# A new order of the side work in the seven-product projection and in the MLA attention of a decoder layer

**Trace summary.** The page is one execution under the profiler, slowest core; times in us unless marked ns, Lnnn a source line. Parts: engine busy times, 40 slices in busy tenths (PEclk is TensorE's granted clock), DMA queues, the critical chain, the costliest instruction groups (busy, mean ns, idle before and its releaser), DMA issues.

```text
span 1429.9 us, 19077 instructions
## 1 busy us (share of the span) xinstructions
PE 1417.8 (99%) x7030; PEld 1193.4 (83%) x7030; DVE 1038.2 (73%) x1481; ACT 680.0 (48%) x1101; POOL 158.7 (11%) x164
## 2 busy tenths in 40 slices
PE   8999999999999999999999999999999999999998
PEld 7999888878788888878888888888888888888887
DVE  6797556646866658849737788888777787688886
ACT  6344456646455542246412555555555555534332
POOL 2002511112270122113000000000000000000000
PEclk9999999999999999999999999999999999999999
DMA  7023111240211223357632122222222223890222
GB/s 271 1 73 122 42 55 53 64 141 30 61 53 39 74 83 89 83 186 245 228 128 83 50 89 89 89 89 74 89 88 69 80 88 120 312 387 20 96 75 80
DMA packets 130965, 149.80 MB, mean 105 GB/s; under 512 B 11386, under 2 KB 95789, under 8 KB 130605
## 3 DMA queue, kind: packets, MB, share of 16 engines
q1 hardware_dynamic: 130688, 148.54, 31.5%
q10 hardware_dynamic: 189, 0.08, 0.0%
HBM read 111.70 MB, written 36.31 MB: 104 GB/s over the span
## 4 chain that ended last, share of the span: by engine, by line
PE 94%; DVE 3%; ACT 1%; issue 1%; DMA 1%; POOL 0%; SPq 0%; ACTq 0%; DVEq 0%
PE ps L2466 29%; PE ps L926 17%; PE ps L2773 5%; PE ps L2775 5%; PE ps L2774 5%; PE ps L2864 4%; PE ps L1115 3%; PE ps L3346 2%; PE ps L3344 2%; PE ps L3345 2%; PE ps L428 2%; PE ps L1094 2%; PE ps L429 2%; PE ps L430 2%; PE ps L1770 2%; PE ps L469 2%
## 5 line engine op out<-in xcount | busy, mean ns | idle before, releaser
L2466 PE MATMUL ps<-split_arena 128*128 128x512 f32 x1320 | 306.8, 389 | 0.0
L2466 PEld LDWEIGHTS ps<-split_arena 128*128 128x128 f32 x1320 | 247.5, 188 | 51.5 <-issue 0.3
L926 PE MATMUL ps<-split_arena 128*128 128x512 f32 x1152 | 289.3, 399 | 0.6 <-ACT plain_arena L961 0.5
L926 PEld LDWEIGHTS ps<-split_arena 128*128 128x128 f32 x1152 | 208.8, 188 | 40.9 <-issue 1.3
L2649 ACT ACTIVATE down_ops<-down_all 128x1024 fp32r<-128x1024 f32 x77 | 81.6, 1062 | 115.5 <-PE ps L2775 115.4
L2668 DVE TENSOR_TENSOR down_ops<-down_all,down_ops 128x1024 fp32r<-128x1024 f32 x77 | 94.0, 1222 | 46.3 <-ACT down_ops L2649 46.1
L2466 PE MATMUL ps<-up_b,split_arena 128*128 128x512 f32 x528 | 126.5, 389 | 0.0
L2773 PE MATMUL ps<-down_ops 128*128 128x512 f32 x308 | 119.9, 389 | 0.5 <-DVE down_ops L2668 0.5
L2775 PE MATMUL ps<-down_ops 128*128 128x512 f32 x308 | 119.8, 389 | 0.0
L2774 PE MATMUL ps<-down_ops 128*128 128x512 f32 x308 | 119.8, 389 | 0.0
L2466 PEld LDWEIGHTS ps<-up_b,split_arena 128*128 128x128 f32 x528 | 99.1, 188 | 20.6
(11 more groups left out here) (441 smaller groups left out, 2643.8 us busy)
## 6 DMA issues: line engine op xcount, KB each, us to landing
plain_arena<-in_w_in SPq DMA_DIRECT2D x24, 512.0 KB, 3.9
scr_gate<-plain_arena SPq DMA_DIRECT2D x48, 256.0 KB, 2.0
plain_arena<-scr_gate SPq DMA_DIRECT2D x24, 512.0 KB, 4.4
plain_arena<-in_w_up SPq DMA_DIRECT2D x22, 512.0 KB, 5.1
up_raw<-in_w_up SPq DMA_DIRECT2D x22, 512.0 KB, 4.7
scr_act<-plain_arena SPq DMA_DIRECT2D x22, 512.0 KB, 2.6
down_all<-scr_act SPq DMA_DIRECT2D x18, 512.0 KB, 9.8
down_all<-in_w_down SPq DMA_DIRECT2D x18, 512.0 KB, 10.7
```

Of the source, the lines that this page charges most:

```text
L926: mm = nc.tensor.matmul(m.ps[:, self.banks[half], :], w[:, k, :], src[:, k, h * BANK:(h + 1) * BANK], start=(j == 0), stop=(j == self.PER_ ...
L2466: mm = nc.tensor.matmul(o, self.w[j][w][:, k, :], self.h[j][k][h], start=(j in self.OPENS and k == 0 and n == 0), stop=(k == self.HK - 1 a ...
```

**Starting point.**

- time, median of 3: 1431.42 us (1431.31 to 1431.7)
- the profiled execution: its own time, its span: 1431.7 us, 1429.9 us
- PE busy: 1417.8 us (99%)
- DVE, ACT, POOL busy: 1038.2, 680.0, 158.7 us (73%, 48%, 11%)
- chain that ended last, by engine: PE 94%, DVE 3%, ACT 1%, issue 1%, DMA 1%
- granted TensorE clock: 1.000
- projection matmuls of the seven jobs (L467 to L469): 57.8 to 122 us
- MLA attention, first transposes (L1080): 360.5 us

**Computes.**

```python
def mixer_block(h, cos, sin, w_in, ...):
    proj = h @ w_in
    c_q, c_kv, k_r, fq, fk, fv, f_logit, u, gate_logits = jnp.split(proj, split_points, axis=-1)
    q = jnp.einsum('bsr,rhd->bshd', rms_norm(c_q, q_lat_norm_g), w_uq)
    kv = jnp.einsum('bsr,rhd->bshd', rms_norm(c_kv, kv_lat_norm_g), w_ukv)
    k_nope, v_mla = kv[..., :MLA_NOPE_DIM], kv[..., MLA_NOPE_DIM:]
    k_mla = jnp.concatenate([k_nope, k_rope], axis=-1)
    q_mla = apply_rope_tail(rms_norm(q, mla_q_norm_g), cos, sin)
    k_mla = apply_rope_tail(rms_norm(k_mla, mla_k_norm_g), cos, sin)
    o_mla = causal_block_attention(q_mla, k_mla, v_mla).reshape(bsz, seq, MLA_WIDTH)
...
    o_fox = causal_block_attention(q_fox, k_fox, v_fox, cum_log_f).reshape(bsz, seq, FOX_WIDTH)
    o_s5 = s5_branch(u, ...)
    branches = jnp.stack([o_mla, o_fox, o_s5], axis=2)
    gates = jax.nn.sigmoid(gate_logits.reshape(bsz, seq, N_BRANCHES, D_MODEL))
    projected = jnp.einsum('bsnw,nwd->bsnd', branches, w_branch)
    return jnp.einsum('bsnd,bsnd->bsd', gates, projected) @ w_out
```

**Change tried.** In the projection, the first four lat_squares of ScalarE go between the copies of job 7 instead of ahead of them, and the last one between the copies of job 5. On VectorE split_b(4) goes ahead of lat_scales(0), split_b(5) from the middle of fourth_sum to ahead of it, split_b(6) ahead of the sixth low part, and the last block of job 5 ahead of the splits of the next weights. In the MLA attention the scaling and rotation of head 1 lie at the end of steps 0, 1, 2 and 4, where three were at the end of 0, 2 and 2 and the last ahead of the maximum in step 4; the move of the tables goes from step 5 to step 4. The 32 small loads of the S5 C matrices are all issued ahead of the gate units instead of eight in each of four units, and one gate split of GpSimd waits for the third normalisation instead of the second.

```diff
@@ scalar, pair()
             split_b(3)
-            for t in range(4):
-                lat_squares(t)
             p7 = copy_block(7, 1, 1)
             for t in range(4):
                 next(p7)
+                lat_squares(t)
             split_b(4)
...
             for t in range(4):
                 next(p5)
-                if t < 3:
-                    lat_squares(4 + t)
+                lat_squares(4 + t)
             split(1, 0), split(1, 1)
-            lat_squares(7)
@@ vector, fourth_sum() and pair()
             step(V.tensor_tensor(z, f32(s_hi[1]), f32(s_lo[1]), ALU.add))
-            split_b(5)
             step(V.tensor_tensor(z, a12[0], z, ALU.subtract))
...
             lat_means(0)
+            split_b(4)
             lat_scales(0)
-            split_b(4)
...
+            split_b(5)
             fourth_sum()
             for t in range(4):
                 add_block(4, 1, 0, t, 6)
+            split_b(6)
             sum_low(1, 6, whole, s_sum[1])
-            split_b(6)
-            for t in range(3):
+            for t in range(4):
                 add_block(5, 1, 1, t, 5)
             split(1, 0), split(1, 1)
-            add_block(5, 1, 1, 3, 5)
@@ MLA attention, vector
-    LATER = {0: ((1, 1, 0),), 2: ((1, 1, 1), (1, 0, 0)), 4: ((1, 0, 1),)}
-    FIRST_IN_STEP = 4
-    MOVED = 5
+    LATER = {0: (1, 1, 0), 1: (1, 1, 1), 2: (1, 0, 0), 4: (1, 0, 1)}
+    MOVED = 4
@@ MLA, sync
-        for unit in range(MLA_ATT - 1):
-            fill.load(sp)
-            fill.store(sp, 0)
-            if unit < 4:
-                i, g = divmod(unit, 2)
-                vj = m.ins[("s5_c_re", "s5_c_im")[i]][0].rearrange("(j g) h p -> g j h p", g=2)
+        for i, v in enumerate((m.ins["s5_c_re"], m.ins["s5_c_im"])):
+            vj = v[0].rearrange("(j g) h p -> g j h p", g=2)
+            for g in range(2):
                 for j in range(GR // 2):
                     sp.dma_start(m.s5_c[i][j * GC:(j + 1) * GC, g * ST:(g + 1) * ST], vj[g, j]).then_inc(m.s5_c_in, 16)
-            fill.store(sp, 1)
+        fill.sync(sp, MLA_ATT - 1)
@@ MLA, gpsimd
-        pool.wait_ge(att.normed, 2)
+        pool.wait_ge(att.normed, 3)
         fill.gpsimd(pool, 1)
```

More of the change, by code:

```diff
@@ L1300, in vector @@
                     self.split_lo(dve, f)
-            if self.later:
-                self.later(dve, s, True)
             if s + 2 < ATT_STEPS and i != 6:
@@ L1314, in vector @@
             if self.later:
-                self.later(dve, s, False)
+                self.later(dve, s)
         g = ATT_STEPS // 4 - 1
@@ L1600, in later_head, with later @@
             pool.wait_ge(late_rows, 2 * (h - 2) + 2 - which)
-    def later(dve, s, first):
-        if s == MOVED and not first:
+    def later(dve, s):
+        if s not in LATER:
+            return
+        h, which, turned = LATER[s]
+        if turned:
+            rope(which, h, slice(0, TT), kept_rope[:, 0], kept_rope[:, 1], [kept_tmp[:, i] for i in range(2)]).then_inc(rows, 1)
+        else:
+            dve.wait_ge(rstd_done, 3)
+            scale(which, h, None)
+        if s == MOVED:
             for i in range(2):
                 nc.vector.tensor_copy(moved[i], kept_rope[:, i]).then_inc(tables_moved, 1)
[L1606 to L1613, removed]
     fill = m.gate_fill
```

**Estimate beforehand.** The prediction took TensorE, 99% busy, to bound the kernel. It added 2.5 us for the seven jobs, 1.0 us for the MLA attention and 0 for the small loads to 1431.4: 1434.9 us, range 1431.3 to 1437.4.

**Outcome.** Slower: a run takes 0.62% more time than it did.

The changed kernel took 1440.31 us against 1431.4 us (medians): ratio 1.0062, 95% interval 1.0049 to 1.0076, so 8.9 us slower. Its profiled execution took 1440.18 us, with a span of 1438.3 us against 1429.9 us.

A forecast was written before the change was run, and what follows sets the result against it.

The forecast's parts named there:

- What bounds the kernel: Whole kernel: TensorE, 99% busy, bounds it, so the change can gain almost nothing.
- The seven jobs of the projection: Seven-product part: VectorE idles 4.2 us more, its last product ends at 115.8 us, and TensorE stands 2.5 us.
- the sum: Whole kernel: 1431.4 us before, plus 2.5 and 1.0 us of TensorE waiting, gives 1434.9 us.
- The rotations of head 1 in the MLA attention: MLA attention: six rope operations (1.9 us) ahead of step 2's normalisation leave TensorE idle about 1.0 us more.
- The 32 small loads: SyncE's queue: about 14 us of loads ahead of gate weights wanted only some 18 us later, costing 0.

**Why the prediction was wrong.**

The prediction was 1434.9 us, in a range up to 1437.4; the kernel took 1440.31. The way was right and the size was not: 8.9 us instead of 3.5.

**What bounds the kernel: right.** TensorE was 99% busy before, so only new waits of it could move the time, and all 8.4 us between the two profiled spans are TensorE's waits and its slower clock behind one of them.

**The seven jobs of the projection, 2.5 us: right.** The step said that VectorE would idle for ScalarE's squares and for its high parts of the fifth and the sixth weight (splits 4 and 5), end its last product for the seventh job near 115.8 us and keep TensorE waiting 2.5 us. The trace has idle times of 3.48, 1.27 and 1.23 us, 115.64 us for that end, a wait of 2.2 us, and jobs that end 2.4 us late. With this part alone the kernel took 1435.34 us, 3.8 us more: about 2.4 of wait, and in seven of ten executions at least 1.1 us at a lower mean clock, which the sum had not. The margin was small: the low part and the split must be ready at 113.4 us, and before the change the later of them was ready 1.3 us early.

**The rotations of head 1 in the MLA attention, 1.0 us: right in kind, off in size.** The step priced only the rotation put at the end of step 1, which makes the normalisation of step 2 late; there TensorE lost 0.7 us. The price took 0.83 us for that normalisation; in the changed kernel it took 0.42 us, and GpSimd's split, which before ran beside it (374.60 to 376.97), had moved behind it. The second rotation, put behind the maximum at the end of step 4, was not priced and cost 0.9 us: VectorE idled 0.71 us for the scores ahead of that maximum and then did the rotation and the move of the tables ahead of the next normalisation. With the MLA steps alone changed the kernel took 1433.43 us, 1.9 us more. GpSimd's moved split (380.93 to 383.3) now lay beside VectorE's multiplication of two SBUF operands, which took 2.31 us instead of 0.95:

```profile
380.93 2.39 POOL L968 TENSOR_TENSOR split_arena<-plain_arena,split_arena 128x1024 fp32r<-128x1024 f32 x1 [10.78 <-DVE plain_arena L1255]
...
381.83 2.31 DVE L1570 TENSOR_TENSOR plain_arena<-plain_arena,stat 128x768 f32<-128x768 f32 x1
```

That added nothing: TensorE was 2.9 us behind the kernel before at 380.90 and still 2.95 us at 392.88 (389.93 before), and VectorE was idle again for the 0.71 us shortly behind the multiplication. The Trainium skill says of this (GPSIMD Engine Reference, Specifications) that GpSimd shares its SBUF interfaces with VectorE and that VectorE's instructions with two SBUF inputs contend; the 2.31 and 0.95 us agree.

**The 32 small loads, 0 us: wrong, and this is the main cause.** The step said that they take about 14 us of SyncE's queue and that the gate weights behind them are wanted only 18 us later. Both are about true (four times the 3.67 us it used is 14.7, and it was 15.8; with the weights sent 16 us earlier TensorE waited still). What it left out is the other thing behind them in SyncE's program: the store of the finished gate half (the gate product for half of the tokens), which frees the one staging tile into which ScalarE empties TensorE's PSUM bank. Before the change ScalarE wants the tile for its next copy at 394.5 us and TensorE the bank at 395.3 us; now the store left only at 396.92. So TensorE stood 3.01 us, and the next six matmuls took 2.90 us instead of 1.63 at a granted clock of 0.50, which is the 1.2 GHz level; by the starts of TensorE's instructions that is 3.2 and 1.5 us lost. With the order of the loads alone the kernel took 1437.9 us, 6.35 us more. With the weight load put first and only the stores behind the small loads it still lost 4.2 us, so it is the store and not the weights. With only 16 of the 32 loads moved ahead, the store left at 386.81 and the time was 1431.72 us, that of before. With SyncE's order put back, the rest of the change took 1437.46 us, 2.85 us less than the whole.

The Trainium skill bears on the length of the wait. DMA: Bandwidth & Descriptors, on queues, rings and completion order, says that on each DMA engine the descriptors of SyncE's ring are consumed in order, though a later one may finish first. The runs are in line with it: the tile was free 2.2 us behind the store's issue with only the small loads in front of it, and 4.25 us with a 512 KB load just ahead.

**Why the parts alone sum to more than the whole.** The small loads, the jobs and the MLA steps, each changed alone, cost 6.35, 3.8 and 1.9 us, together about 12 against 8.9. In the whole change the wait for the store hides delays of TensorE that come between the start of the small loads and the wait: with the loads alone the wait was 3.68 us and the half clock lasted about 6 us, in the whole change 3.01 us and 3 us. So by the trace the loads are worth 4.7 of the 8.4 us there (3.2 of wait, 1.5 of clock). By medians, putting them back saved only 2.85 us; the profiled run of that kernel had, behind the jobs, a stretch of half clock that cost 1.6 us and that the profiled run of the whole change had not, so clock losses differ from execution to execution. The fastest execution of each, both at a mean clock of 1.000, took 1438.78 and 1436.16 us, 2.6 us apart. The loads' share of the 8.9 us is thus between 2.6 and 4.7 us, by which executions are compared.

**The clock: missing from the sum.** In the traces four waits of 2.1 to 3.7 us have the clock at half behind them; the 2.2 us wait of the jobs has it in one trace and a clock of 1.00 in two. It also varies between executions of one kernel: with the weight load first, seven of ten took 1435.6 to 1436.5 us at a mean clock of 0.999 and three 1434.5 to 1434.7 us at 1.000. The Trainium skill (TensorE: Matmul & The Clock Gate, What's actually happening) has the array's clock throttled by default and released by activity, at 1.2 or 2.4 GHz; the granted clocks of 0.50 and 1.00 are these two levels. What decides whether a wait is followed by the low level was not tested.

**What to carry to other kernels.**

Ahead of a long run of small DMA issues, list everything that the same engine's program has behind it, stores above all: a store that frees a staging tile has a deadline as hard as a load's, and its time is the run's issue time (0.49 us for each load here) plus the landing (2.2 us here, and 2 us more behind a 512 KB load). Here 16 loads ahead of the store cost nothing and 32 cost 6.35 us, so split such a run at the slack that the trace shows. In a kernel where TensorE is 99% busy, price beside a new wait like those here (2.1 to 3.7 us) the slower matmuls that may follow it (1.5 us lost behind the 2.1 and the 3.0 us wait).

**What was not expected of the hardware.**

- A single wait of TensorE of 2.1 us (with the small loads alone moved, behind the weight load) was followed by a granted clock of 0.50: six matmuls took 2.90 us instead of 1.63. Behind 3.7 us the low level lasted about 6 us, behind 3.0 us about 3 us.
- The kernel with the jobs alone changed, whose trace shows a 2.2 us wait, ran at 1433.9 to 1434.1 us with a mean clock of 1.000 and at 1435.2 to 1436.5 us with 0.999.
- The small DMA issues (4 KB each) on SyncE's queue took 0.45 to 0.52 us each in runs of 16 (7.26 to 8.37 us).
